# Ring, split weights and expert slots begin 64 bytes further in each partition

### What does this kernel compute?

```python
def reference(x, ...):
    x = first_block(x, ...)    # hybrid mixer (window attention and gated linear attention), then 32 experts, top 4
    x = second_block(x, ...)   # recurrent mixers, then a convolutional FFN, d_ff = 2816
    return third_block(x, ...) # FFN, gMLP, FFN, FFN, sparse attention, FFN

def moe_ffn(h, ...):           # in the first block
    u = xb @ w_mlp1[e] + b_mlp1[e]
    ...
    return a @ w_mlp2[e] + b_mlp2[e]
```

### What was edited?

The small tile `line` (64 bytes, with the norm's moments in it) is laid first instead of behind `unit`. So `expert`, `ring`, `hi`, `lo`, `const`, `causal`, `x`, `xa` and `unit` all begin 64 bytes further. What is laid after them stays where it was, but for `m_hi` and `m_lo` of the first block, which move by 64 bytes as well, since `edge` in front of them grows from 960 to 1024 bytes.

```diff
 def lay_start(k):
+    line = k.sb("line", [128, 16])
+    k.t["moments"], k.t["quart"], k.t["warm"] = line[:, 0:6].rearrange("p (b n) -> p b n", b=2), line[:, 6:10], line[:, 10:11]
     with ExitStack() as c:
         k.sb("expert", [128, NEXP, 2 * SLOT], F32, c)
     k.sb("ring", [128, NSLOT, SLOT])
...
     for n in ("xa", "unit"):
         k.sb(n, [128, 2, DM])
-    line = k.sb("line", [128, 16])
-    k.t["moments"], k.t["quart"], k.t["warm"] = line[:, 0:6].rearrange("p (b n) -> p b n", b=2), line[:, 6:10], line[:, 10:11]
...
-    k.sb("edge", [128, 232], F32, c)
+    k.sb("edge", [128, 248], F32, c)
     k.sb("m_hi", [128, KC, 256], F32R, c)
```

### What did one profiled run look like?

How to read it: one execution, slowest core, us unless ns; L and a number is a source line. 1 busy time by engine, 2 the same in 40 slices (tenths; PEclk the granted TensorE clock), 3 DMA queues, 4 the chain that set the end, 5 groups by cost and what they waited for, 6 DMA issues and landing times.

```text
span 2640.9 us, 39144 instructions
## 1 busy us (share of the span) xinstructions
PE 2495.0 (94%) x16618; PEld 1762.1 (67%) x16618; DVE 1334.1 (51%) x1850; ACT 911.9 (35%) x1239; POOL 260.2 (10%) x181
## 2 busy tenths in 40 slices
PE   7988999999999999879999999999999999999998
PEld 6752323333323333278899899999899999887997
DVE  4551222212223212189777765756675665686755
ACT  4441111111111111055545544554444444435443
POOL 3000000000000000021000101254020010203200
PEclk8999999999999999989999999999999999999999
DMA  9689999999999999953455566455466466451562
GB/s 335 227 308 428 427 427 409 428 428 427 427 421 412 428 427 428 425 175 124 152 192 191 171 219 209 160 182 186 160 226 208 158 209 209 142 194 35 181 210 102
DMA packets 248986, 713.68 MB, mean 270 GB/s; under 512 B 12563, under 2 KB 186345, under 8 KB 223910
## 3 DMA queue, kind: packets, MB, share of 16 engines
q1 hardware_dynamic: 237424, 690.26, 68.4%
q10 hardware_dynamic: 9446, 15.97, 1.8%
q0 software_dynamic: 1936, 4.87, 0.6%
HBM read 710.01 MB, written 1.05 MB: 269 GB/s over the span
## 4 chain that ended last, share of the span: by engine, by line
PE 51%; DVE 4%; ACT 2%; issue 1%; POOL 0%; DVEq 0%; ACTq 0%; POOLq 0%
PE bank L429 19%; PE bank L671 13%; PE bank L434 9%; PE bank L623 4%; PE bank L703 2%; ACT ap L3932 1%; PE bank L2668 1%; PE bank L3443 0%; PE bank L887 0%; PE bank L467 0%; DVE lo L371 0%; DVE stats L3206 0%; DVE xa L3204 0%; ACT hi L362 0%; PE bank L3746 0%
## 5 line engine op out<-in xcount | busy, mean ns | idle before, releaser
L371 DVE TENSOR_TENSOR lo<-ring,hi 128x2048 fp32r<-128x2048 f32 x251 | 601.7, 2403 | 246.8 <-ACT hi L362 246.6
L362 ACT ACTIVATE hi<-ring 128x2048 fp32r<-128x2048 f32 x251 | 475.9, 1899 | 131.6 <-PE bank L671 105.1
L2118 PE MATMUL bank<-expert,xg 128*64 128x512 f32 x1664 | 388.6, 606 | 28.9 <-DMA expert<-in_w_mlp 28.5
L429 PE MATMUL bank<-x_hi,hi 128*128 128x256 f32 (+1 forms) x1576 | 366.2, 278 | 0.0
L429 PE MATMUL bank<-x_lo,hi 128*128 128x256 f32 (+1 forms) x1576 | 363.7, 277 | 0.0
L429 PEld LDWEIGHTS bank<-x_hi,hi 128*128 128x128 f32 (+1 forms) x1576 | 295.7, 188 | 3.3 <-issue 1.8
L429 PEld LDWEIGHTS bank<-x_lo,hi 128*128 128x128 f32 (+1 forms) x1576 | 295.5, 188 | 2.2 <-issue 0.7
L2118 PEld LDWEIGHTS bank<-expert,xg 128*64 128x64 f32 x1664 | 114.6, 138 | 241.6 <-issue 209.0
L2248 DVE TENSOR_TENSOR acc<-bank,acc 128x512 f32<-128x512 f32 x100 | 62.1, 682 | 333.4 <-PE bank L2226 333.3
L434 PE MATMUL bank<-x_hi,lo 128*128 128x256 f32 (+1 forms) x1576 | 195.3, 276 | 0.7 <-DVE lo L371 0.7
L2201 PE MATMUL bank<-expert,aT 128*64 128x512 f32 x832 | 185.9, 596 | 4.6 <-DMA expert<-in_w_mlp 4.5
(11 more groups left out here) (697 smaller groups left out, 3914.0 us busy)
## 6 DMA issues: line engine op xcount, KB each, us to landing
expert<-in_w_mlp SPq DMA_DIRECT2D x192, 2048.0 KB, 19.0
ring<-in_l_ffn_w_in SPq DMA_DIRECT2D x88, 1024.0 KB, 5.1
ring<-in_l_ffn_w_out SPq DMA_DIRECT2D x44, 1024.0 KB, 4.8
ring<-in_w_ada SPq DMA_DIRECT2D x24, 1024.0 KB, 7.0
ring<-in_l_gm_w_in SPq DMA_DIRECT2D x24, 1024.0 KB, 5.2
ring<-in_ffn_w_up SPq DMA_DIRECT2D x22, 1024.0 KB, 5.0
ring<-in_w_in SPq DMA_DIRECT2D x21, 1024.0 KB, 8.4
ring<-in_l_gm_w_out SPq DMA_DIRECT2D x12, 1024.0 KB, 4.8
```

Of the source, the lines that this page charges most:

```text
L362: e.activation(k.half("hi", u), k.slot(j), ACT.Copy).then_inc(*k.up("hi_done"))
L371: e.tensor_tensor(k.half("lo", u), k.slot(k.units[u][0]), k.half("hi", u).bitcast(F32), SUB).then_inc(*k.up("lo_done"))
L429: e.matmul(o, l, r, start=fresh, stop=False, skip_group_check=True)
L2118: i = e.matmul(banks[n][j][h * CAP:(h + 1) * CAP, :], x, W[:, (2 * h + j) * 512:(2 * h + j + 1) * 512], start=c == 0, stop=False, skip_gro ...
```

### How fast was the old version?

| | before |
|---|---|
| median of 3 runs | 2650.47 us (2649.39 to 2657.6) |
| profiled execution, own time | 2642.71 us |
| profiled execution, span | 2640.9 us |
| mean granted TensorE clock | 0.979 |
| TensorE matmul busy | 2495.0 us (94%) |
| TensorE weight load busy | 1762.1 us (67%) |
| VectorE busy | 1334.1 us (51%) |
| ScalarE busy | 911.9 us (35%) |
| moved by DMA | 713.68 MB, mean 270 GB/s |

### Did it help?

New time over old: 1.0132, so slower.

The changed kernel is slower: median 2678.86 us (2676.76 to 2681.38, 4 runs) beside 2649.93 us (2642.66 to 2657.6, 4 runs) for the kernel before, a ratio of 1.0132 with a 95% interval of 1.0114 to 1.0151.

The account below looks back on a forecast made before the run. Transfers were taken to bound the expert stage, TensorE the second and third blocks. Unchanged paces and transfers summed to 0 us, so 2650 us, between 2622 and 2684 us.

Parts of the forecast that it names:

- No work is added; it can act only through addresses, in the second and third blocks: Second and third blocks: operands go from different halves of 128 bytes to the same half; no work added or removed.
- The half of 128 bytes alone doesn't set the pace, so I expect that the paces stay as they are, a sum of 0 us: Third block shows 113.4 and 117.8 ns per matmul under unchanged addresses, so paces stay: 0 us, 2650 us.
- Strongest way to the other side: equal halves hold the slow pace of the first block, 33 us more, 2683 us: Second and third blocks: 10,750 x 0.7 x 4.4 ns, 33 us more; slower by over 0.3% had chance 0.29.
- The price of 4.4 ns: Second and third blocks: time per matmul taken to separate the fast pace, 113.4 ns, from the slow one, 117.8 ns.
- The 10,750 matmuls: Count of matmuls taken to run in the second and third blocks, used to size both pace changes.
- the three in ten: Share of the second and third blocks' matmuls taken to run at the slow pace already; 0.7 would slow down.
- If equal halves bring the fast pace everywhere, 14 us are saved: Second and third blocks: all at the fast pace saves 10,750 x 0.3 x 4.4 ns, 14 us; faster by over 0.3%: 0.29.
- A start 64 bytes further might cost DMA rate in the expert stage: Expert stage: 1% of lost DMA rate over its 850 us would add 8.5 us; expected 0 us.

### Why was the prediction wrong?

**The main cause of the measured slowdown (2678.86 us beside 2649.93).** In this kernel the pace of back-to-back matmuls depends on the distance between the starts of their two operands in a partition, activations minus weights, modulo 256 bytes. The change took that distance from 192 to 128 bytes in the second and third blocks. In the third block 32 matmuls of 256 columns then took 3.80 or 3.84 us instead of mostly 3.63, and 24 of 512 columns 5.58 instead of 5.49. Moving only the activations of the kernel before, to distance 128, cost the same (2676.87 us, ratio 1.0118), and giving the changed kernel its distance of 192 back, with the weights still shifted, took all of it away (2645.1 us beside 2645.6, ratio 0.9994).

The paces also add up to the loss. From one matmul's start to the next, 5184 matmuls of 256 columns with moving activations in the third block went from a mean of 113.9 to 119.2 ns (27.3 us), and some 1,470 of 512 columns from 229.0 to 232.4 ns (5.0 us). The same two kinds in the second block give 4.6 and 1.2 us, and the 720 of 256 columns with moving weights 0.9 us. That is an estimate of 39 us, for 38.7 us between the two profiled spans. Other engines' work isn't behind it. Where of the other three compute engines only VectorE is busy in the third block, the 256-column pace is 113.9 ns before and 119.4 after; where only ScalarE is, 113.8 and 119.4.

**"No work is added; it can act only through addresses, in the second and third blocks": right.** The first piece of the second block's FFN started at 1297.15 us before and at 1297.20 after; all of the 38.7 us between the spans but this 0.05 us arose behind it.

**"The half of 128 bytes alone doesn't set the pace, so I expect that the paces stay as they are, a sum of 0 us": the step that failed.** The first half of it is true: with the activations moved by 128 bytes, which leaves every tile in its half, the kernel took 2669.14 us, ratio 1.0094. The conclusion was not. Two paces under one layout (3.63 and 3.77 us) were taken as a sign that addresses have no say. In fact the distance decides which paces are to be had: at 192 there are two, 3.63 and 3.77, and at 128 there were 3.80 and 3.84. So the term put at nothing was 28.9 us by the medians. The trace of the kernel before held a pointer: the first block, at distance 128 all along, ran at 118.5 ns, which is 3.79 us for 32. The prediction had read this pace, and used it only to say that equal halves don't make things faster.

**"Strongest way to the other side: equal halves hold the slow pace of the first block, 33 us more, 2683 us": right in mechanism**, for a reason one step off. It took "same half of 128" where distance 128 of 256 is what counts, and slower by over 0.3% got a chance of 0.29. That its 33 us came near the measured 28.9 is in part luck, for two of its terms erred to opposite sides. The price of 4.4 ns was too low for 256 columns (5.4 to 6.6 ns against the quick pace) and too high for 512 (3.8 ns). The 10,750 matmuls were too many, as about 9,400 of them multiply split operands; and the three in ten that were put at no loss, being at the slower pace already, lost 1 to 2 ns each.

**"If equal halves bring the fast pace everywhere, 14 us are saved": did not happen**; no distance but 192 showed 3.63 us as its usual pace.

**"A start 64 bytes further might cost DMA rate in the expert stage": no.** It moved 425 GB/s with the shift and 424 without.

The Trainium skill, in "TensorE: Matmul & The Clock Gate", section "Step-by-step: what each phase is for", says that TensorE reads SBUF through two independent ports, one for the streamed operand and one for the stationary one, and that matmuls in a row follow each other after N cycles. N cycles at 2.4 GHz would be 106.7 ns for 256 columns, an estimate from that page; this case has 113.4 to 120.0 ns at clock 1.00, so its trace doesn't agree to that last step. The excess changes with the distance of the two operands. This suggests that the two reads are not without effect on each other here; where they meet wasn't measured.

### What carries over to other kernels?

When a layout changes and a stage is bound by matmuls in a row, work out the distance between the starts of the moving and the stationary operand modulo 256 bytes for each pair, note which of the two moves, and compare the time of a run of equal matmuls in the chain before and after, not busy shares. Shift the activations with the weights, or pad, to keep a distance that is known to be quick. Before one argues "the address can't matter, since one address shows two paces", look whether stages at another distance show the same two, and take a stage that already has the new distance as the forecast for the others.

### What did the runs show of the hardware?

The paces by distance (start of the activations minus start of the weights, modulo 256 bytes) in the second and third blocks, 64 bytes being the finest step tried. The first pieces after other work, which can take 0.2 us longer, are left out. The activations move in most of the 256-column products, the weights in those of 512 columns.

| distance modulo 256 | 32 matmuls, 256 columns | 24 matmuls, 512 columns |
|---|---|---|
| 0 | 3.83 to 3.84 us | 5.47 us |
| 64 | 3.77 us, a few of 3.63 | 5.60 us, some of 5.59 |
| 128 | 3.79 to 3.80, or 3.83 to 3.84 us | 5.57 to 5.58 us |
| 192 | 3.63 to 3.65, or 3.77 us | 5.49 or 5.51 us |

- With 256 columns, 3.63 us for 32 matmuls at distance 192 is 3.7 to 5.5% less than the 3.77 to 3.84 us at the others. The best distance for 256 columns isn't the best for 512 (192 against 0). A layout with the 256-column pairs at 192 and the 512-column pairs at 0 wasn't run.
- At one distance, either of two paces can hold for many microseconds. At 192 the third block's third FFN began at 3.77 us and went over to 3.65 after one slower group of 512 columns (5.60 us), both before and with the distance given back; the second block's FFN ran whole at 3.77 us in one layout and whole at 3.63 us in another with the same distance. The 256-column products of gMLP in which the weights move all took 3.77 us in the kernel before, at distance 192; with the distance given back two of them took 3.63. What picks the pace was not found. It may be part of why executions of the kernel before spread from 2639 to 2658 us; that is argued, not shown.
- A period of 128 bytes is excluded: the activations moved by 128 bytes gave 2669.14 us, beside 2645.13. A further 256 bytes changed nothing in the third block (the run with the distance given back, 2645.1 us). What steps finer than 64 bytes do is open. At which point the reads of the two operands hinder each other, if that is the cause, was not measured.
